# Delta rule beside an output projection: the 32 parts of the projection in chosen rounds

**Profile.** How to read it: one execution, slowest core, us unless ns; L and a number is a source line. 1 busy time by engine, 2 the same in 40 slices (tenths; PEclk the granted TensorE clock), 3 DMA queues, 4 the chain that set the end, 5 groups by cost and what they waited for, 6 DMA issues and landing times.

```text
span 3422.9 us, 52272 instructions
## 1 busy us (share of the span) xinstructions
PE 3189.9 (93%) x21690; PEld 2576.4 (75%) x21690; DVE 1963.2 (57%) x3488; ACT 1322.5 (39%) x2204; POOL 370.6 (11%) x334
## 2 busy tenths in 40 slices
PE   6898899999999899999999988889999989999998
PEld 5676778888787688887767765667777768778887
DVE  4545467764433577754466357487777754564444
ACT  2434233223323342223343236465655634333321
POOL 0001100000000000000000000154555510000000
PEclk9998999999999999999999999989989989999999
DMA  3220024442222134432311220211111103323321
GB/s 132 68 74 1 26 80 148 137 141 93 74 87 74 39 121 147 133 127 92 111 51 56 64 96 1 86 54 42 45 36 42 48 11 118 111 86 99 99 95 65
DMA packets 296298, 274.81 MB, mean 80 GB/s; under 512 B 9344, under 2 KB 284928, under 8 KB 295296
## 3 DMA queue, kind: packets, MB, share of 16 engines
q1 hardware_dynamic: 291808, 256.07, 23.2%
q10 hardware_dynamic: 4256, 15.40, 1.3%
HBM read 265.16 MB, written 6.29 MB: 79 GB/s over the span
## 4 chain that ended last, share of the span: by engine, by line
PE 81%; DVE 10%; ACT 5%; issue 2%; POOL 0%; DMA 0%; DVEq 0%; POOLq 0%; ACTq 0%; SPq 0%
PE ps L95 80%; DVE f L107 3%; DVE f L101 2%; DVE r L101 2%; PE ps L98 1%; ACT f L92 1%; ACT r L92 1%; ACT f L88 1%; DVE f L104 1%; ACT f L89 1%; ACT L88 1%; DVE f L110 1%; POOL f L101 0%; DVE f L3804 0%; DVE f L113 0%
## 5 line engine op out<-in xcount | busy, mean ns | idle before, releaser
L95 PE MATMUL ps<-r,r 128*128 128x512 f32 (+2 forms) x10344 | 2430.4, 394 | 85.9 <-DVE r L101 67.1
L95 PEld LDWEIGHTS ps<-r,r 128*128 128x128 f32 x10344 | 1916.5, 190 | 521.8 <-issue 89.9
L101 DVE TENSOR_TENSOR r<-f,r 128x1024 fp32r<-128x1024 f32 (+2 forms) x628 | 653.8, 1048 | 406.8 <-ACT r L92 401.8
L95 PE MATMUL ps<-f,f 64*64 64x64 f32 (+8 forms) x10430 | 716.8, 257 | 121.7 <-ACT f L92 42.6
L92 ACT ACTIVATE r<-f 128x1024 fp32r<-128x1024 f32 (+2 forms) x555 | 509.4, 929 | 739.9 <-PE ps L95 608.7
L95 PEld LDWEIGHTS ps<-f,f 64*64 64x64 f32 (+3 forms) x10430 | 591.4, 154 | 266.9 <-issue 92.2
L101 POOL TENSOR_TENSOR f<-f,f 128x512 f32<-128x512 f32 (+2 forms) x272 | 326.0, 1211 | 489.9 <-ACT f L88 234.8
L92 ACT ACTIVATE f<-ps 128x256 f32<-128x256 f32 (+4 forms) x448 | 188.6, 446 | 485.8 <-PE ps L95 372.5
L107 DVE SCALAR_TENSOR_TENSOR f<-f,f,f 128x128 f32<-128x128 f32 (+2 forms) x566 | 323.2, 573 | 46.7 <-ACT f L88 30.6
L101 DVE TENSOR_TENSOR f<-ps,f 128x512 f32<-128x512 f32 (+7 forms) x339 | 184.1, 554 | 280.3 <-PE ps L95 270.0
L88 ACT ACTIVATE f<-ps 128x512 f32<-128x512 f32 (+3 forms) x213 | 117.4, 557 | 563.8 <-PE ps L95 563.4
(11 more groups left out here) (35 smaller groups left out, 729.2 us busy)
## 6 DMA issues: line engine op xcount, KB each, us to landing
f<-in_w_mlp_up SPq DMA_DIRECT2D x32, 1024.0 KB, 6.0
f<-in_w_mlp_down SPq DMA_DIRECT2D x32, 1024.0 KB, 6.1
f<-in_w_ff SPq DMA_DIRECT2D x32, 1024.0 KB, 5.2
f<-in_w_in SPq DMA_DIRECT2D x26, 1024.0 KB, 5.0
f<-in_w_ada SPq DMA_DIRECT2D x48, 512.0 KB, 3.9
f<-in_w_in SPq DMA_DIRECT2D x40, 512.0 KB, 3.5
f<-in_w_in_odd SPq DMA_DIRECT2D x12, 1024.0 KB, 5.2
f<-in_w_in_even SPq DMA_DIRECT2D x11, 1024.0 KB, 5.1
```

Source lines behind the costliest of these rows:

```text
L95: return self.e.matmul(out, l, r, start=first, stop=last)
L101: return self.e.tensor_tensor(out, a, b, op)
```

**Old kernel.**

- median of 3 runs: 3431.42 us (3430.13 to 3439.47)
- the profiled execution's own time: 3424.76 us
- its span: 3422.9 us
- granted TensorE clock, mean: 0.97
- TensorE matmul (PE) busy: 3189.9 us (93%)
- VectorE (DVE) busy: 1963.2 us (57%)
- ScalarE (ACT) busy: 1322.5 us (39%)
- GpSimd (POOL) busy: 370.6 us (11%)
- chain that ended last: PE 81%, DVE 10%, ACT 5%, issue 2%

**Task.**

```python
def even_mixer(h, ...):
    ...
    o_a = gated_delta_rule(q_a, k_a, v_a, g, beta).transpose(0, 2, 1, 3)
    o_a = rms_norm(o_a, gdn_norm_w) * jax.nn.silu(z)
    ...
    o_b = diff_attention(q_b, k_b, v_b, lam)
    o_b = rms_norm(o_b, diff_norm_w) * (1.0 - lambda_init)
    o = jnp.concatenate([o_a.reshape(B, T, GDN_V), o_b.reshape(B, T, DIFF_V)], axis=-1)
    return o.astype(h.dtype) @ w_out

def gated_delta_rule(q, k, v, g, beta):      # state S is 128 x 128 for each head
    ...
    sol = lax.linalg.triangular_solve(a_mat, rhs, left_side=True, lower=True, unit_diagonal=True)
    ...
    def step(S, xs):
        qd, kd, uc, wc, qkc, gl = xs
        v_new = uc - jnp.einsum('bhcd,bhde->bhce', wc, S)
        o = jnp.einsum('bhcd,bhde->bhce', qd, S) + jnp.einsum('bhcs,bhse->bhce', qkc, v_new)
        S = S * gl[..., None, None] + jnp.einsum('bhcd,bhce->bhde', kd, v_new)
        return S, o
```

**Modification.** The parts no longer stand one in each round from 12 to 43, but in the rounds of a list. The rounds 12, 13, 18, 19, 25, 27, 28, 34, 42 and 43 have none, the rounds 44 to 48 have two each, and the others one as before. The addition of a tile to the residual stands in the round after its last part, so it moves from rounds 16, 20, ... 44 to rounds 18, 24, 31, 36, 40, 45 and 47; the last one stands behind the delta rule. The split of the next weights (in `G.act` and `G.dve`) stands where a tile has its first part, as before.

```diff
-    FIRST = 12
+    PARTS = (14, 15, 16, 17, 20, 21, 22, 23, 24, 26, 29, 30, 31, 32, 33, 35, 36, 37, 38, 39, 40, 41, 44, 44, 45, 45, 46, 46, 47, 47, 48, 48)
+
+    def parts(self, r):
+
+        return [divmod(i, 4) for i, at in enumerate(self.PARTS) if at == r]
+
+    def ended(self, r):
+
+        return [n for n, kt in self.parts(r) if kt == 3]
...
     def gdn_pe(self, pe):
...
             if c is None:
-                n, kt = divmod(p - self.FIRST, 4)
-                if 0 <= n < 8:
+                for n, kt in self.parts(p):
                     K.G.part(pe, ("even.out1", n), self.out1.W, n * 128, self.XD, [self.out1.x_done(n)], kt, 4, 512)
                 continue
...
     def gdn_act(self, act):
...
             if c is None:
-                n, kt = divmod(p - self.FIRST, 4)
-                if 0 <= n < 8 and kt == 0:
-                    K.G.act(act, ("even.out1", n))
+                for n, kt in self.parts(p):
+                    if kt == 0:
+                        K.G.act(act, ("even.out1", n))
                 continue
...
     def dve(self, dve):
...
         self.gdn_dve(dve)
+        self.out1.add(dve, 7)
         self.out.dve(dve)
...
     def gdn_dve(self, dve):
...
             if c is None:
-                n, kt = divmod(p - self.FIRST, 4)
-                if 0 <= n < 8 and kt == 0:
-                    K.G.dve(dve, ("even.out1", n))
-                if 0 < n <= 8 and kt == 0:
-                    self.out1.add(dve, n - 1)
+                for n in self.ended(p - 1):
+                    self.out1.add(dve, n)
+                for n, kt in self.parts(p):
+                    if kt == 0:
+                        K.G.dve(dve, ("even.out1", n))
                 continue
```

**Estimate beforehand.** In the first layer's delta rule TensorE waits on short round trips through VectorE, ScalarE and GpSimd. -5.4 - 0.2 - 4.3 + 6.5 = -3.4 us from 3431.4 gives about 3428 us, 8 times in 10 between 3421 and 3434.

**Effect.** Change in run time: -0.34%.

| | kernel before | changed kernel |
|---|---|---|
| median | 3430.88 us (9 runs) | 3416.20 us (9 runs, 3409.83 to 3432.52) |
| ratio | | 0.9966, 95% interval 0.995 to 0.9981 |
| the profiled execution's own time | 3424.76 us | 3423.58 us |
| granted TensorE clock, mean | 0.97 | 0.97 |

The ratio stands for 11.7 us less, by its interval 6.5 to 17 us.

What follows compares the result with a forecast made beforehand.

Steps and rivals of the forecast that it cites:

- the cost of the new end: After the rounds, ten moved parts cost 9.5 us, of which waits hide 1.07 and 1.9; the end grows by about 6.5 us.
- the clock of the second projection: At the end, a TensorE clock that stays up may give back 0.3 us; not in the sum.
- The bank wait in round 28: Chunk 3's transposes wait 4.10 us for a PSUM bank freed by tile 3's late addition; 4.3 us go.
- The full rounds: Rounds 12, 13, 18, 25, 27 and 34, where TensorE would otherwise not wait: removing their parts saves an estimated 5.4 us.
- the four that wait anyway: Rounds 19, 28, 42 and 43: the wait behind the part takes its place, so removal saves only 0.2 us.
- two parts ahead of the second projection are free: Two parts stand behind the spreading; the 3.11 us wait before the second projection hides 1.9 us of part time.

**Why the prediction was right on the bank wait and wrong on the sum.**

- **Main cause.** The change makes the kernel faster by taking TensorE's waits for a PSUM bank out of two rounds and its parts out of rounds that were full, while the new end costs less than they gave. In the changed stage the traces show 9.1 us less. The two bank waits alone, taken away by letting VectorE do two additions one round earlier with all parts in place, gave 4.3 us net in the trace and a ratio of 0.9981 (0.9968 to 0.9994). Putting one of them back into the changed kernel brought 3.52 us of idle time back, and 3.4 us more between the rounds around it, one part more in them included.
- **What failed.** Three terms of the prediction's sum were off: the cost of the new end (6.5 us, measured 3.88), the bank wait of round 20 (not in the sum, 1.5 us) and the clock of the second projection (an aside of 0.3 us left out of the sum, 1.3 us).
- **The bank wait in round 28 was right.** The prediction took 4.3 us for it. It fell from 10.41 to 6.13 us between two parts when only the additions moved, which is 4.3 us; a wait of 0.68 us for GpSimd then took part of it back. The 4.3 us are not all wait: behind it the granted clock was 0.57 for 4 us, and at the full clock, an estimate from the rows, the wait would have cost 2.9. In the Trainium skill, "Perfetto Trace Analysis", section "Matmuls", matmul groups are to go through different PSUM banks, so that emptying one overlaps the next group. The trace agrees as far as it goes: the kernel did rotate its banks and still stood 4.10 us, since the emptying was queued behind other work.
- **A second one was missed.** Round 20 had the same wait, 2.17 us, which the profile put down to "issue". The prediction counted one bank wait; the stretch of rounds 20 to 24 became 1.48 us shorter.
- **The full rounds: sum near, size wrong.** The prediction gave 5.4 us for parts taken out of six full rounds and 0.2 for the four that wait anyway, at 0.95 us a part. A part costs 0.71 us where other matmuls follow (2.86 us for four in a row; 0.69 to 0.71 us in rounds 18, 25 and 34). The total still came near 5.6 us, since the first two parts gave 2.77 us: TensorE ran the second of them at a granted clock of 0.51, where a part costs about 1.6 us. The view that a wait takes the place of the part was right for the four: in the opening of chunks 2 and 3 the wait for the scaled keys grew from 1.27 to 1.98 and 1.97 us, just a part's 0.7, and rounds 35 to 43 together, which lost two parts, became 0.12 us shorter. It does not hold as well for the rounds before these: with all of the last ten parts moved and nothing else, the eight of rounds 35 to 42 gave 1.04 us together although a lowered clock took some 1.9 us there, so nearer 0.4 us a part.
- **The end was over-priced.** The prediction had it grow by 6.5 us; it grew by 3.88. Eight parts at 0.71 and not 0.95 us explain 1.9 us of the difference, a sum from the rows. Most of the rest is the stretch from the spreading to the second projection, 4.16 us instead of 4.64, since the spreading no longer runs on a lowered clock. That two parts ahead of the second projection are free was right: from the spreading to the projection pass 4.27 us with only them moved there, and 4.27 us in the run that only makes two additions earlier and has none there. The Trainium skill, "TensorE: Matmul & The Clock Gate", section "Wait — 56ns, not 53.3ns?", gives 215.7 ns from start to start for 512 columns at the full clock. By that figure, an estimate, a part would cost 0.65 us; the 238 ns measured here in a run of twelve decide.
- **The clock was under-priced.** The prediction named 0.3 us and left it out of its sum. With only the last two parts moved ahead of the second projection, its 96 matmuls took 22.04 us instead of 23.36, as in the changed kernel; when they were taken away from there again, 23.65. That is 1.3 to 1.6 us. It held in every trace: 22.02 to 22.04 us in the five with the two parts there, 23.36 to 23.84 in the three without. In the rounds 14 to 17 the first trace shows another 0.55 us from an earlier return of the clock, but that stretch took 13.40 to 14.72 us in the three traces of the changed kernel, 14.75 in that of the kernel before, and 13.38 in one of a kernel with the old parts there. The Trainium skill, "TensorE: Matmul & The Clock Gate", section "What's actually happening", has the lower level as the default state and activity as what lifts it. The traces agree for this wait: with 3.11 us of standing still the projection began at 0.50, with 1.72 us at 1.00. They do not agree from 324 to 336 us of the kernel before, where TensorE was busy all the time at 0.50 to 0.51.
- **The whole.** The stage accounts for 9.1 us in each of three traces; against the first of them the forecast of 3.4 missed 2.6 us at the end, 1.5 in round 20, 1.3 of clock in the second projection and the 0.55 of rounds 14 to 17, and a wait of 0.3 us in round 29 went the other way. The ratios, 0.9966 (0.995 to 0.9981) and, timed again, 0.9957 (0.994 to 0.9974), say 11.7 and 14.8 us. Both intervals hold 9.1 us, but what lies beyond it was found in no trace and stays open: the kernel before alone ran between 3422 and 3447 us in one series, and one stretch at half clock near 1900 us cost 9.4 and 10.9 us in two of the three traces of the changed kernel.

**What to carry to other kernels.**

Where banks are given out in turn, count the takes from a slow tile's last matmul to the one that gets its bank, and look where the instruction that frees it stands in its engine's queue: moving two vector additions ahead of long queued work bought 4.3 us here, at no cost. Price a filler of back-to-back matmuls by the distance between starts (0.71 us), not by the duration in its row (0.95 us), and put it where the engine would wait: in a full round it costs all of that, beside a short round trip some 0.4 us, in a wait longer than itself nothing. Then look at the clock after each wait: two free fillers ahead of a long run of matmuls saved 1.3 us in it, and with all fillers taken out of a stretch of small matmuls, in the one trace of it, the clock fell behind them and cost 3.7 us.

**What the runs showed of the hardware that I had not expected.**

- A TensorE that is busy all the time can stay at the lower level. In the kernel before, with small matmuls and one part a round, PE was busy for all of 324 to 336 us at a granted clock of 0.51 and 0.50, after 2.71 us of waiting. In the second block it was busy for all of 1900 to 1910 us at 0.50 in one execution, and at 1.00 in another of the same program; the group of 120 matmuls there took 28.13 us in one and 17.84 in the other.
- The clock also fell where no single wait was long: with no parts in rounds 35 to 43, waits of 0.47 to 0.88 us between groups of small matmuls were followed by 12 us at 0.50, and the 16 matmuls of chunk 3's new values took 3.78 us instead of 2.05.
- The lower level can come after a wait, when TensorE is at work again. With the last two parts away from the second projection and a wait of 3.12 us, the granted clock was 1.00 from 437 to 441 us, through the wait, 0.82 from 441 to 443 and 0.50 from 443 to 445, with the engine busy for all of the last 4 us.
